# A decoder layer on 8 cores: late rows, mixer order, one tensor's place, and twenty unread matmuls between the projection and the second block

### What does this kernel compute?

```python
h = x * (1 + sc1) + sh1
x = layer_norm(ALPHA * x + 0.5 * (1 + g1) * swiglu(h, w_gate_up1, w_down1), ln1_g, ln1_b)
h = x * (1 + sc2) + sh2
q, k, v, u, b_gate, c_gate = split(h @ w_in)
mix = concat([window_attention(rope(q), rope(k), v), b_gate * conv3(c_gate * u)]) @ w_out
x = layer_norm(ALPHA * x + (1 + g2) * mix, ln2_g, ln2_b)
h = x * (1 + sc3) + sh3
x = layer_norm(ALPHA * x + 0.5 * (1 + g3) * swiglu(h, w_gate_up2, w_down2), ln3_g, ln3_b)
```

### What was edited?

- Mixer, TensorE: the transpose of the halo keys goes ahead of the second half of `b_gate(high)`, `conv_inputs(3)` ahead of `turn_probs(2)`.
- Mixer, ScalarE: `copy_kT(HALO)` ahead of the copy of B; the copies of u and of the probabilities ahead of `exps(2)`; `copy_u(3)` ahead of two copies of probabilities. VectorE: `residual(1, 3)` ahead of `softmax_norm(2)`.
- After the projection TensorE runs `keep_busy`: 20 matmuls of 128 x 512 on pieces long there, into the bank of `gate_up(G2)`, which then starts that bank anew; nothing reads them.
- The late `norm_row`s leave the place among the `turn_late`s: three follow `gate_up(G2)`, in banks 7, 0 and 1, the fourth uses bank 7 again. The two waits of `gate_up(G2 + 1)` and `down(G2)` on them go; one wait comes ahead of the fourth, and a wait on `s_rowuse` 8 moves up ahead of `turn_gate(2, 0)`.
- In chunk 0, ScalarE does `silu` before four `hi` instead of between two and two, and VectorE `product` before four `lo` and two `residual`; the third `residual` goes to chunk 1.
- `pick` (24 bytes per partition) is placed behind `cols`, so that `sg` to `cols` start 24 bytes lower.

```diff
-            b_gate(high)
+            b_gate(high[:2])
             turn_k(HALO)
+            b_gate(high[2:])
...
+            conv_inputs(3)
             turn_probs(2)
             turn_probs(3)
-            conv_inputs(3)
...
-            norm_row(0, 2)
-            turn_late(0)
-            turn_late(1)
-            norm_row(1, 2)
-            turn_late(2)
-            norm_row(2, 2)
-            turn_late(3)
+            keep_busy()
+            for i in range(GU):
+                turn_late(i)
...
+                if c == 0:
+                    for i in range(3):
+                        norm_row(i, 2)
...
+            def keep_busy():
+                pe.wait_ge(s_rowuse, 4)
+                wait_lo(pe, SECOND[0])
+                hi, lo = w(SECOND[0], HALF)
+                for i in range(BUSY):
+                    pe.matmul(gu_bank(G2), hi[:, 0, 0:P], hi[:, 1], start=True, stop=True)
...
-            return bank[5 - i % 2] if ln == 1 else bank[(5, 2, 3, 1)[i]]
+            return bank[5 - i % 2] if ln == 1 else bank[(7, 0, 1, 7)[i]]
...
-                if 0 in ks and p == G2 + 1:
-                    pe.wait_ge(s_rowuse, 5)
...
-                elif p == G2:
-                    pe.wait_ge(s_rowuse, 7)
...
-                if c < FC - 1:
+                if 0 < c < FC - 1:
                     hi(n[0])
                     hi(n[1])
                 silu(p)
-                for m in n[2:]:
+                for m in n[2:] if c else n:
                     hi(m)
...
                 product(p)
+                for m in n[2:] if c else n:
+                    lo(m)
                 if c == 0:
                     residual(2, 0)
                     residual(2, 1)
+                if c == 1:
                     residual(2, 2)
-                for m in n[2:]:
-                    lo(m)
```

More of the change, by code:

```diff
@@ L127 @@
 GATE2 = units(2, GATE)
+BUSY = 20
 OUT_ORDER = [*range(PAIRS, KT), *range(PAIRS)]
@@ L306, in build @@
         rows_raw = gate_row[0:2 * N_ROWS, 1, :]
-        pick = sb("pick", [2 * N_ROWS, N_ROWS], F32R)
         sg = sb("sg", [P, 2, CHUNK])
@@ L315, in build @@
         cols = sb("cols", [P, N_COLS])
+        pick = sb("pick", [2 * N_ROWS, N_ROWS], F32R)
         pos = sb("pos", [P, 2], I32)
@@ L816, in norm_row @@
                     pe.wait_ge(s_rowuse, i - 1)
+                if ln == 2 and i == 3:
+                    pe.wait_ge(s_rowuse, 5)
                 spread_row(row_bank(i, ln), 2 * (ln - 1) + i // 2, i % 2).then_inc(s_row, 1)
+            def keep_busy():
[4 more added lines that the diff above has]
+                    pe.matmul(gu_bank(G2), hi[:, 0, 0:P], hi[:, 1], start=True, stop=True)
             def turn_b():
@@ L907, in _ @@
             down(p - 1, range(1, FT))
+            pe.wait_ge(s_rowuse, 8)
             turn_gate(2, 0)
@@ L910, in _ @@
             down(p)
-            pe.wait_ge(s_rowuse, 8)
             spread_row(bank[0], 4, 0)
@@ L1119, in _ @@
             copy_kT(OWN)
+            copy_kT(HALO)
             act.wait_ge(s_b, 1)
             act.activation(b_sb, b_bank, ACT.Copy).then_inc(s_bc, 1)
-            copy_kT(HALO)
             exps(0)
@@ L1125, in _ @@
             copy_u(0)
-            exps(2)
-            exps(3)
             copy_u(1)
@@ L1130, in _ @@
             copy_probsT(1)
+            exps(2)
+            exps(3)
             copy_u(2)
+            copy_u(3)
             copy_probsT(2)
             copy_probsT(3)
-            copy_u(3)
             act.wait_ge(s_pv, PAIRS)
@@ L1540, in _ @@
             short_conv(1)
+            residual(1, 3)
             softmax_norm(2)
             softmax_norm(3)
-            residual(1, 3)
             short_conv(2)
@@ L1568, in _ @@
                     lo(SECOND[11])
-                if c < FC - 1:
+                if 0 < c < FC - 1:
                     lo(n[0])
                     lo(n[1])
-                else:
+                elif c:
                     sum_units(GATE2[5:7])
                 product(p)
+                for m in n[2:] if c else n:
+                    lo(m)
                 if c == 0:
```

### Where does the old version spend its time?

The page is one execution under the profiler, slowest core; times in us unless marked ns, Lnnn a source line. Parts: engine busy times, 40 slices in busy tenths (PEclk is TensorE's granted clock), DMA queues, the critical chain, the costliest instruction groups (busy, mean ns, idle before and its releaser), DMA issues.

```text
span 418.1 us, 4782 instructions; the slowest of 8 cores (405.2 to 418.1 us)
## 1 busy us (share of the span) xinstructions
PE 379.4 (91%) x1632; PEld 295.4 (71%) x1632; DVE 332.6 (80%) x570; ACT 191.3 (46%) x284; POOL 0.2 (0%) x4
## 2 busy tenths in 40 slices
PE   4299897999999999998999999795899999999991
PEld 1278675778888888886876768642677888888880
DVE  0799888688979998887679668798877888888857
ACT  2534446563434554344041544241846666666220
POOL 0000000000000000000000000000000000000000
PEclk9999899999999999999999999997678888888885
DMA  7999999999999999999999799799999999996001
GB/s 201 333 343 343 319 317 343 346 326 303 341 341 337 312 325 341 340 333 306 345 320 317 250 292 330 240 320 333 333 340 304 295 323 331 331 302 240 2 0 50
DMA packets 34322, 122.80 MB, mean 294 GB/s; under 512 B 3949, under 2 KB 4333, under 8 KB 34298
## 3 DMA queue, kind: packets, MB, share of 16 engines
q1 hardware_dynamic: 33866, 122.36, 89.7%
q10 hardware_dynamic: 432, 0.14, 0.2%
HBM read 121.96 MB, written 0.52 MB: 293 GB/s over the span
## 4 chain that ended last, share of the span: by engine, by line
PE 71%; DVE 13%; DMA 9%; issue 2%; SPq 2%; ACT 2%; DVEq 0%; ACTq 0%
PE banks L514 19%; PE banks L516 19%; PE banks L515 19%; DMA raw<-weights_dram 9%; PE banks L529 5%; DVE w_lo L1175 4%; PE banks L872 3%; PE banks L598 2%; SPq L492 2%; DVE raw L1181 2%; ACT w_hi L925 1%; PE banks L777 1%; PE banks L564 1%; DVE at_s L1506 1%; PE banks L569 1%
## 5 line engine op out<-in xcount | busy, mean ns | idle before, releaser
L1175 DVE TENSOR_TENSOR w_lo<-raw,w_hi 128x1024 fp32r<-128x1024 f32 x132 | 156.1, 1221 | 17.0 <-ACT w_hi L925 16.7
L925 ACT ACTIVATE w_hi<-raw 128x1024 fp32r<-128x1024 f32 x132 | 134.6, 1055 | 24.4 <-DMA raw<-weights_dram 17.1
L514 PE MATMUL banks<-w_hi,h_hi_lo 128*128 128x512 f32 x264 | 112.0, 424 | 13.5 <-DVE w_lo L1175 10.8
L515 PE MATMUL banks<-w_lo,h_hi_lo 128*128 128x512 f32 x264 | 109.0, 413 | 0.0
L516 PE MATMUL banks<-w_hi,h_hi_lo 128*128 128x512 f32 x264 | 109.0, 413 | 0.0
L1181 DVE SCALAR_TENSOR_TENSOR raw<-raw,cond_row 128x1024 f32<-128x1024 f32 x72 | 86.8, 1220 | 13.2 <-DMA raw<-weights_dram 13.0
L514 PEld LDWEIGHTS banks<-w_hi,h_hi_lo 128*128 128x128 f32 x264 | 53.7, 203 | 27.0 <-issue 11.5
L516 PEld LDWEIGHTS banks<-w_hi,h_hi_lo 128*128 128x128 f32 x264 | 53.7, 203 | 11.6
L515 PEld LDWEIGHTS banks<-w_lo,h_hi_lo 128*128 128x128 f32 x264 | 53.8, 204 | 10.4
L514 PE MATMUL banks<-w_hi,a_hi 128*128 128x512 f32 x132 | 55.4, 420 | 0.8 <-issue 0.8
L515 PE MATMUL banks<-w_lo,a_hi 128*128 128x512 f32 x132 | 53.9, 408 | 0.0
(11 more groups left out here) (147 smaller groups left out, 240.0 us busy)
## 6 DMA issues: line engine op xcount, KB each, us to landing
raw<-weights_dram SPq DMA_DIRECT2D x230, 512.0 KB, 17.2
x_own<-x_dram SPq DMA_DIRECT2D x1, 512.0 KB, 5.9
x_halo<-x_dram SPq DMA_DIRECT2D x1, 512.0 KB, 8.3
out_dram<-x_own SPq DMA_DIRECT2D x2, 256.0 KB, 2.1
mask<-mask_dram SPq DMA_DIRECT2D x1, 128.0 KB, 17.1
cols<-cols_dram ACTq DMA_DIRECT2D x1, 70.0 KB, 7.5
ident<-ident_dram ACTq DMA_DIRECT2D x1, 64.0 KB, 3.0
gate_row<-rows_dram SPq DMA_DIRECT2D x1, 48.0 KB
```

The source lines that it names most:

```text
L514: pe.matmul(ps, st_hi, mv_hi, start=first, stop=False)
L515: pe.matmul(ps, st_hi, mv_lo, start=False, stop=False)
L925: act.activation(w_hi[:, i % SPLIT_SLOTS, :], raw_place(n), ACT.Copy).then_inc(s_hi, 1)
L1175: dve.tensor_tensor(w_lo[:, s, :], raw_place(n), w_hi[:, s, :].bitcast(F32), ALU.subtract).then_inc(s_lo, 1)
```

### How fast was the old version?

| | us |
|---|---|
| median of 2 runs | 421.55 (420.55 to 422.54) |
| the profiled execution | 419.9 |
| its span on the slowest core, 7 | 418.1 |
| spans of the eight cores | 405.2 to 418.1 |
| TensorE busy, core 7 | 379.4 (91%) |
| VectorE busy | 332.6 (80%) |
| ScalarE busy | 191.3 (46%) |

### Did it help?

Run time went down by 5.2%.

The changed kernel's fastest execution took 399.26 us, the median of 11 was 411.18 (up to 426.64); the kernel before took 420.6 beside it (median of 10). The ratio is 0.948, with a 95% interval of 0.938 to 0.959. The times of the changed kernel come mainly in two groups, near 400 and near 411, as a chip grants its cores 1.00 or, to some of them, 0.81 in the second block; the ratio and the profile are of the first group. On that chip the kernel before took 419.6 or more in every execution, what cores at 0.81 cost it, so that about half of the 5% is clock: the two medians, each with cores at 0.81, are 411.18 and 420.6, a ratio of 0.978. On two other chips, where both kernels also had executions with all cores at 1.00, the ratio of those was 0.979 each time (0.974 to 0.985; 0.975 to 0.983 with one tensor moved back), so that a gain of 2% is not certain there.

The account below looks back on a forecast made before the run. TensorE was taken to pace the second block, its clock deciding about 11 us. Slowest core 407.2 less 2.9 (mixer) and 5.3 (to chunk 2) is 399.0, plus 1.8 around the span: 401 us; range 397 to 415.

Parts of the forecast that it names:

- Gap and clock: Behind the projection: 20 matmuls, 4.6 us, fill TensorE's gap of 4.51 + 0.5 us, and the clock stays at 1.00.
- Mixer: Mixer: TensorE's waits of 0.74, 0.85 and 1.38 us go, so the projection starts 2.9 us earlier.
- To chunk 2: First late transpose to chunk 2: 19.3 to 19.4 us instead of 24.7, -5.3, with a 2 us wait for `act_lo(0)`.
- The end: Last chunks: landings do not move; the last `down` pieces come up to 0.7 us late, hidden by TensorE work.
- beyond -10 us: Last chunks: with a gain of more than 10 us the transfers would bound the kernel.
- Alignment: Tensors moved by 24 bytes: zero effect taken, at most 0.1 us either way per projection half.
- Sum: Whole kernel: core 3 slowest, 407.2 - 2.9 - 5.3 = 399.0 us; with 1.8 around the span, 401 us.
- the first rival: Second block: 0.81 comes all the same, giving 411.4 us, by the median 413; chance 0.33.
- The skill's rule: Dense matmuls on a third core of a die bring 13/16 clock within about 5–20 µs; by it 411, not 401.

Follow-up runs that it names:

- e3: The kernel before with only the mixer's order on all three engines as changed; median 439.31 us against 441.87 for the kernel before.
- e6: The changed kernel with late residuals behind `act_lo` of chunks 1 to 3, fourth late row's matmul one chunk later; cores at 1.00 398.85 us, best 402.81.
- e7: The changed kernel with `pick` in its old place; cores at 1.00 397.5 us against 405.45 for the kernel before, best 400.63, median 405.97.
- e10: e6 with all eight last-gate units loaded behind the last two `down` pieces, first five sums in chunk 9; cores at 1.00 394.4 us, best 397.31.
- e1: The changed kernel without the 20 matmuls, on a chip at 0.81 early; median 435.31 us against 441.87 for the kernel before.
- e4: The changed kernel without the 20 matmuls and with the mixer's old order; median 437.0 us against 441.87 for the kernel before.
- e9: The changed kernel without the 20 matmuls, on a chip that reaches 1.00; cores at 1.00 399.85 us, best 403.51, median 404.9.

### Why was the prediction right, and where it was not?

**Gap and clock: right.** 1.00 on all cores over the gap; 0.35 us of idle left. The 20 matmuls took 5.15 us, not 4.6: about 0.26 each, so they end a third of a microsecond ahead of the layer norm.

**Mixer: right in mechanism, 0.2 too high.** From the end of the wait-free part ahead of the scores to the projection, before 271.24 - 245.13 = 26.11, after 268.05 - 244.63 = 23.42: -2.7, not -2.9. The missing part is the wait ahead of the projection, of which 0.51 us stayed where I let all 1.38 go. e3 alone gave 2.6.

**To chunk 2: right to a tenth, by two errors that cancel.** From the first transpose, forecast against measured: first `gate_up` 2.05 and 2.14, late rows 7.55 and 7.79, chunk 1 8.45 and 8.67, `act_lo` done 16.1 and 15.9, chunk 2 19.3 and 19.32. The wait was 2 us in the forecast and 1.25 measured: TensorE came later than I had it, VectorE a little sooner.

**The end: right on the first chip.** ScalarE waits 0.2 us for landings there on core 7, up to 0.9 on the others. A chunk between two `a_hi` of ScalarE takes 317.98 - 309.55 = 8.43 us on core 7 where 8.52 was taken; that is the place. The bound "beyond -10 us" was met by e6 at about -9.8 on its first chunks (8.65 and 1.2), and 8.4 us of waits came on one core.

**Alignment: wrong.** Zero was taken, from the projection alone. There it is right, but in `down`, 396 ns a matmul before and 391 to 389 after, it is worth about 1.9 us a core at 1.00, and no other term is off by as much.

**Sum: near, in part by luck.** Worked out -8.2 us a core. The fair measure of it is e7, which keeps the old place: -7.95, of which 2.7 come in the mixer and 5.4 behind the start of the projection (129.8 us from there to the end of the span on all eight cores, 135.2 on cores 2 and 3 of the kernel before). The changed kernel itself should then gain about 10. On the first chip it did, by the two cores that can be compared (405.2 and 407.2 before, 396.1 and 396.2 after, 9.1 and 11.0 less); on the second it was 8.65, with the waits for landings at the end as the likely reason, which no run isolates. 399.0 was the span named; 394.4 to 397.2 came, and 401 us against 399.0.

**The reason against the first rival: wrong.** I held that 0.81 comes "only when all cores went from half to full clock together, a step the change removes", and gave it 0.33 against 0.46. It came in 9 of the 12 listed executions of the changed kernel on the first chip, on two to four cores, and the median there, 411.2, is the rival's 411.4. The step is not needed for it, as e10 shows; what was said for the rival, the densest stretch, is where it came in the profiles of the kernel before and of e10, but that stretch was also passed at 1.00. What brings it stays open. Whether the 20 matmuls make 0.81 more frequent (20 of 30 against 15 of 35) stays open: the numbers are too small, and chips differ more than that.

**The skill's rule, weighed again.** The Trainium skill ("TensorE: Matmul & The Clock Gate", Part 1) lets a peak-current limit slow a whole die to 13/16. The value agrees with the 0.81 of the slowed cores of the kernel before and of e10. In the executions of the changed kernel two cores of a die were often at 0.81 and two not, as cores 6 and 7 beside 4 and 5, so that the unit seen here is the pair. The chip of e1 to e4 fits the rule's trigger best: its second die was at 0.81 from about 30 us. On the other chips it does not fit, with 186 us and more of dense work at 1.00.

### What carries over to other kernels?

Where an engine's waits are long enough to cost clock, take away the wait behind the gap together with the gap: matmuls that nothing reads gave 1.15 us a core alone, since the next wait lost the clock again, while the order of rows and mixer, with the place, gave 7.25 without them (e9). Ask of a gain near the end whether transfers follow it; 1.2 us of a removed wait were worth nothing on a chip where the last chunks waited for landings. Compare the length of a steady chunk before and after, even where nothing in it was meant to change: that shows what moving a tensor did, and two kernels that differ in place as well measure nothing else. And before a clock is credited to an edit, count executions on more than one chip.

### What did the runs show that I had not expected?

- Moving tensors by 24 bytes changes the `down` matmuls that read them from 396 to about 390 ns, and both blocks with them.
- Kernels that differ this little have cores at 1.00 from 100 us through the first block on three chips and a die at 0.81 from about 30 us on a fourth; the kernel before took 412 us in the median on one and 442 on another.
- 0.81 comes from 1.00 directly, to pairs of cores of either die, and the pairs beside them keep 1.00 through 90 us of the same work.
- The clock was lost after idles of 2.61 us and more beside these transposes, and kept over the 0.35 and 0.94 us with eight transposes between them.
